# A maximum over partitions in a decoder step: from GpSimd's all-reduce to TensorE, VectorE and TensorE

**Profiler page.** One profiled execution on the slowest core, in us unless ns is written; L12 is line 12 of the kernel. 1 busy time (PEld: TensorE's weight loads), 2 busy tenths in 40 slices (PEclk: granted clock), 3 DMA queues, 4 the chain that ended last, 5 costly groups with the idle time before them and its releaser, 6 DMA issues.

```text
span 1248.6 us, 23962 instructions
## 1 busy us (share of the span) xinstructions
PE 1208.0 (97%) x9212; PEld 1088.3 (87%) x9212; DVE 799.0 (64%) x1347; ACT 511.9 (41%) x925; POOL 202.0 (16%) x342
## 2 busy tenths in 40 slices
PE   6999999989999899999999999999999999999998
PEld 6987877779997799999999877677899969999998
DVE  6577575675774776654556866756867567766442
ACT  5332432353352455643432324332544335665331
POOL 2252532410100000000012723225110000000000
PEclk9999999989999999999999999999999999999999
DMA  9625765753579555454575447557546793555452
GB/s 367 229 71 158 224 197 152 222 193 135 182 296 369 220 175 177 173 199 169 185 257 190 134 140 230 162 152 246 209 146 236 313 392 121 187 175 195 171 186 86
DMA packets 76912, 250.40 MB, mean 201 GB/s; under 512 B 11472, under 2 KB 46624, under 8 KB 56448
## 3 DMA queue, kind: packets, MB, share of 16 engines
q1 hardware_dynamic: 61408, 197.22, 44.8%
q0 software_dynamic: 13424, 45.47, 11.2%
q10 hardware_dynamic: 1968, 6.18, 1.3%
HBM read 241.60 MB, written 7.46 MB: 199 GB/s over the span
## 4 chain that ended last, share of the span: by engine, by line
PE 81%; DVE 7%; DMA 4%; ACT 3%; issue 3%; PEld 1%; POOLq 0%; POOL 0%; SPq 0%; DVEq 0%; ACTq 0%; PEldq 0%
PE ps L1493 51%; PE ps L1502 21%; DMA ring<-in_units 3%; PE ps L1773 2%; DVE ring_r L788 2%; PE ps L1936 1%; PEld ps L1493 1%; DVE ssn L1130 1%; PE ps L1733 1%; PE ps L1732 1%; DMA big<-in_pages 1%; ACT big_r L468 1%; ACT qkA L468 1%; DVE rB L811 1%; DVE xg_r L804 1%
## 5 line engine op out<-in xcount | busy, mean ns | idle before, releaser
L1493 PE MATMUL ps<-qkA_r,ring_r 128*128 128x264 f32 x880 | 253.3, 288 | 0.0
L1502 PE MATMUL ps<-wuq_b,latT 128*128 128x260 f32 x1024 | 251.0, 396 | 1.1 <-ACT sc L468 0.9
L1502 PEld LDWEIGHTS ps<-wuq_b,latT 128*128 128x128 f32 x1024 | 193.6, 195 | 47.1 <-issue 14.9
L389 POOL DMA_DIRECT2D big<-in_pages x256 | 138.6, 542 | 215.3 <-DVEq L752 185.0
L1493 PEld LDWEIGHTS ps<-qkA_r,ring_r 128*128 128x128 f32 x880 | 169.1, 192 | 0.0
L1493 PE MATMUL ps<-big_r,ring_r 128*128 128x264 f32 x512 | 145.5, 284 | 0.0
L788 DVE TENSOR_TENSOR ring_r<-ring,latT_r 128x2048 fp32r<-128x2048 f32 x41 | 94.0, 2292 | 55.2 <-ACT latT_r L468 54.3
L468 ACT ACTIVATE latT_r<-ring 128x2048 fp32r<-128x2048 f32 (+1 forms) x43 | 80.6, 1875 | 104.8 <-DMA ring<-in_units 104.8
L468 ACT ACTIVATE qkA<-ps 128x512 f32<-128x512 f32 x86 | 51.1, 594 | 150.5 <-PE ps L1502 145.2
L1493 PE MATMUL ps<-xg_r,latT_r 128*128 128x264 f32 (+1 forms) x384 | 110.2, 287 | 0.0
L1493 PE MATMUL ps<-qkA_r,latT_r 128*128 128x264 f32 x320 | 93.4, 292 | 9.3 <-DVE xg_r L804 9.0
(11 more groups left out here) (378 smaller groups left out, 2865.3 us busy)
## 6 DMA issues: line engine op xcount, KB each, us to landing
ring<-in_units SPq DMA_DIRECT2D x135, 1024.0 KB, 4.9
big<-in_pages POOLq DMA_DIRECT2D x256, 144.0 KB, 3.3
latT<-in_pages SPq DMA_DIRECT2D x256, 128.0 KB, 2.7
big<-in_units SPq DMA_DIRECT2D x12, 1024.0 KB, 9.8
mat<-in_mats POOLq DMA_DIRECT2D x2, 2048.0 KB, 12.1
mat<-in_units SPq DMA_DIRECT2D x4, 1024.0 KB, 8.8
xg<-in_memt SPq DMA_DIRECT2D x2, 1024.0 KB, 5.5
out_mk<-latT ACTq DMA_DIRECT2D x2, 1024.0 KB, 3.9
```

Source lines behind the costliest of these rows:

```text
L389: pool.dma_start(lat[:, s, pg, :], pages[bass.ds(at_page[pg] * DEPTH + l, 1), :, 256:544] .rearrange("a p n -> p (a n)")).then_inc(lat_in[ ...
L1493: ins = mm(out, a(i, k), b(j, k), start=first and k + n == 0, stop=last and k == KD - 1 and n == 2)
L1502: ins = mm(out, a, b, start=i == 0, stop=i == len(pairs) - 1)
```

**Old kernel.**

| what | before |
|---|---|
| time, median of 3 runs | 1247.49 us |
| the profiled execution: its own time | 1250.57 us |
| the profiled execution: its span in the trace | 1248.6 us |
| TensorE matmul (PE) busy | 1208.0 us, 97% |
| VectorE (DVE) busy | 799.0 us, 64% |
| ScalarE (ACT) busy | 511.9 us, 41% |
| GpSimd (POOL) busy | 202.0 us, 16% |
| PE in the chain that ended last | 81% |
| the page pairs' matmuls (line L1502) in that chain | 21% |

**Task.**

```python
past_lat = cache_mla_latent[page_table, l].reshape(n_dec, past, KV_RANK)      # KV_RANK = 256
past_kr  = cache_mla_krope[page_table, l].reshape(n_dec, past, QK_ROPE)       # QK_ROPE = 32
...
s = jnp.einsum('bqhd,bkhd->bhqk', qb, k, preferred_element_type=jnp.float32) * scale
s = jnp.where(mask[None, None], s, -jnp.inf)
p = jax.nn.softmax(s, axis=-1).astype(v.dtype)
return jnp.einsum('bhqk,bkhd->bqhd', p, v)
```

**Change tried.** GpSimd no longer takes part in the maximum. TensorE transposes the 128 x 4 partial maxima after pair 3; VectorE reduces the 4 x 128 result in PSUM and writes a 4 x 4 diagonal of the four maxima; TensorE multiplies a 4 x 128 block of ones by it after pair 4, which spreads the maxima over all partitions, and VectorE subtracts that PSUM tile from the scores. Exponents, sums and values move: VectorE's subtraction from pair 2 to pair 4, ScalarE's exponentials from pair 3 to pair 5, the values' products on TensorE and their sum on VectorE from pair 5 to pair 6. Behind the last sample the transpose goes between the first two tiles of the memory's keys. Two parts of GLA's output are joined into one, since a bank can no longer stay open over two pairs.

```diff
 # GpSimd
-                def maximum():
-                    wait_ge(sems["dec_max"], at["dec_max"].next())
-                    pool.partition_all_reduce(mx[:, :], mxp[:, :], P, bass.bass_isa.ReduceOp.max).then_inc(sems["dec_amax"], 1)
                 for b in range(1, B):
                     at_page = page_numbers(mybir.EngineType.Pool, b * PAGES)
                     wait_ge(sems["lat_used"], at["lat_used"].free())
                     load(at_page, b % 2, range(PAGES))
-                    maximum()
-                maximum()
 # ScalarE, keys()
-                        if b and pair == 3:
+                        if b and pair == 5:
                             exp(b - 1)
 # VectorE
+                def all_maxima():
+                    top = xs_max[0:H, :]
+                    freed(v.tensor_reduce(top, tile()[0:H, 0:P], AXX, ALU.max))
+                    step(v.tensor_scalar(mx[0:H, :], ident[0:H, 0:H], top, None, ALU.mult))
+                    tell("dec_all")
                 def exponents():
-                    wait("dec_amax")
-                    step(v.tensor_tensor(scw[:, :, :], scw[:, :, :], mx[:, :].unsqueeze(1).broadcast_to([P, S_PAGES, H]), ALU.subtract))
+                    freed(v.tensor_tensor(scw[:, :, :], scw[:, :, :], tile()[:, 0:H].unsqueeze(1).broadcast_to([P, S_PAGES, H]), ALU.subtract))
                     tell("dec_in")
 # VectorE, keys()
                         if n == 1 and b:
                             maxima(before)
-                        elif n == 2 and b:
-                            exponents()
                         elif n == 4 and b:
-                            sums(before)
                             if b < B - 1:
                                 key_queries(b + 1)
                                 rotary_queries(b + 1)
+                        elif n == 6 and b:
+                            sums(before)
                         fill(b, n)
...
+                        elif n == 3 and b:
+                            all_maxima()
+                            if mem:
+                                mem_low((0, 1, 2))
+                        elif n == 4 and b:
+                            exponents()
...
                         elif n == 5:
...
-                            if b:
-                                values(before)
...
                         elif n == 6:
+                            if b:
+                                values(before)
 # VectorE, behind the last sample
+                mem_keys(0, all_maxima)
                 exponents()
+                split_unit(hi_mk)
                 sums(last)
-                mem_keys(0)
-                split_unit(hi_mk)
                 mem_keys(1)
 # TensorE
+                def all_maxima():
+                    wait("dec_max")
+                    ready(nc.tensor.transpose(bank()[0:H, 0:P], mxp[:, :], ident))
+                def spread_maxima():
+                    wait("dec_all")
+                    ready(mm(bank()[:, 0:H], ones[0:H, :], mx[0:H, :], start=True, stop=True))
 # TensorE, keys()
                         pair(b, n)
                         if n == 0 and b:
                             rotary(b - 1)
+                        elif n == 3 and b:
+                            all_maxima()
+                        elif n == 4 and b:
+                            spread_maxima()
                         if n == 5:
...
-                            if b:
-                                values(b - 1)
...
+                        if n == 6 and b:
+                            values(b - 1)
                         fill(b, n)
 # TensorE, behind the last sample
                 rotary(last)
-                mem_keys(0)
+                mem_keys(0, all_maxima)
+                spread_maxima()
                 mem_keys(1)
                 values(last)
```

More of the change, by code:

```diff
@@ L98 @@
     ff_in=0, ff_done=0,
-    pooled_ready=0, dec_amax=0, km_sum=0, xq_sum=0,
+    pooled_ready=0, dec_all=0, km_sum=0, xq_sum=0,
 )
@@ L1201, in keys @@
                             scores(before)
[L1202 to L1205, removed]
+                        elif n == 3 and b:
[4 more added lines that the diff above has]
+                            exponents()
+                            if mem and l == 0:
                                 wait("mem_sq")
@@ L1210, in keys @@
                                 tell("ssum_ready")
-                            mem_low((3, 4, 5, 6, 7))
+                            if mem:
+                                mem_low((3, 4, 5, 6, 7))
                         elif n == 5:
@@ L1236, in _, with mem_keys @@
                     keys(b, b == last)
-                def mem_keys(i):
+                def mem_keys(i, between=None):
                     for c in range(2):
                         freed(v.tensor_tensor(kraw[:, 2 * i + c, :], tile()[:, 0:NM], rBm[:, 0:NM], ALU.mult))
+                        if between and c == 0:
+                            between()
                 scores(last)
@@ L1620, in update @@
                     ready(ins)
-                halves = []
                 def fill(b, n):
@@ L1665, in fill @@
                         ready(ins)
-                    elif part == 8:
+                    elif part == 9:
                         wait("att_ready")
                         wait("gla_state")
[L1669 to L1672, removed]
+                        t = bank()
+                        gla_out(t, 0)
+                        ready(gla_out(t, 1))
                     elif part == 10:
@@ L1835, in mem_keys @@
                         ready(tiles_of(u, tokens, a, NM, i + a == 0), a == 1)
+                        if between and a == 0:
+                            between()
                 rotary(last)
-                mem_keys(0)
+                mem_keys(0, all_maxima)
+                spread_maxima()
                 mem_keys(1)
```

**Predicted.** It took TensorE to carry most of the chain that ended last, in the page pairs. Terms -2 + 3 + 2.5 + 2 = +5.5 us, 4.5 us reaching the end: 1252 us, 1243 to 1260 in 8 cases of 10.

**Effect.** Slower: a run takes 4.8% more time than it did.

The kernel after takes 1305.99 us (median of four runs, 1304.21 to 1311.8) against 1246.76 us of before (four runs; the 1247.49 us above are the median of the first three): 1.048 times as long, with a 95% interval of 1.0453 to 1.0507. The prediction was 1252 us, with a range of 1243 to 1260. Some executions of a kernel run longer at a lower granted clock than its others; the ratios leave out those that are more than 1.5% above its fastest.

What follows compares the result with a forecast made beforehand.

Steps and rivals of the forecast that it cites:

- Most of these waits lie beside a busy TensorE, so I credit about 2 us.: Page pairs: dropping VectorE's 10.0 us all-reduce waits and ScalarE's 17.2 us before exponentials saves about 2 us whole run.
- An added pair costs about 0.3 us ... 3 us.: TensorE: 16 added transposes and 16 spreading products cost 4 to 5 us, some inside idle time, so 3 us.
- The values free a page slot one pair later ... 2 to 3 us.: Sample 6's page loads: no slack, VectorE frees the slot about 1.2 us later, adding 2 to 3 us over two layers.
- Over samples 3, 5 and 6 of both layers I estimate 2 us: After pair 4 TensorE waits for two VectorE instructions behind `fill`, partly coinciding with the page wait: 2 us.
- The strongest way to the other side: If 27.2 us of waits held back pairs and a third returns, against 4 us added: about 1242 us; faster: 0.18.

**Why the prediction was wrong.**

**The main cause.** The maximum's way through TensorE ties TensorE to VectorE, and that is 38 of the 59 us. With the all-reduce on GpSimd and only the later places kept, the kernel took 1267.9 us; with the maximum through TensorE, and GLA's output joined for it, 1306.0 us. Two ties make up most of it. One is the loop: TensorE waits for VectorE's partial maxima and then for its diagonal, with one pair of pages between. With both waits taken out of the changed kernel (constants go through the two products, so it leaves out the softmax's maximum) and everything else in place, it took 1289.5 us, so the loop is worth 16.5 us. The other is the tiles: each sample now sends two more tiles through four banks that VectorE empties in order, among its large `fill` parts. The kernel with the all-reduce on GpSimd, the later places and the joined output took 1271.9 us; with the same instructions written into a tile that was there anyway, 1273.8 us; the changed kernel without the two waits, which sends them through banks of their own, 1289.5 us: some 15 us. That this is the banks is concluded rather than isolated: the last two kernels also differ in where the two products stand and in who supplies the maximum, and the intervals of their ratios only just part (1.017 to 1.0311, 1.0314 to 1.0395). Waits for a bank are in the traces: 5.7 and 3.9 us in the changed kernel without the two waits, and 17.2 us when the same instructions, without waits, and the joined output were added to the kernel before, which has no such waits. The rest of the 15 us I could not locate. The joined output and the added instructions are the remaining 6 of the 38 us. The rest, some 20 us, are the later places of the exponentials and values (1267.9 against 1249.3 us before on the same chip: 18.6 us, ratio 1.0165).

**"Most of these waits lie beside a busy TensorE, so I credit about 2 us."** This was the credit for the all-reduce that goes. VectorE's 10.0 us of waits for it went, but ScalarE's wait before its exponentials stayed (17.9 us for 17.2); with the all-reduce kept and only the later places it was 25.9 us. No run shows a gain from dropping the all-reduce.

**"An added pair costs about 0.3 us ... 3 us."** This was the price of the added transposes and products. It is about right for the instructions: 2 us by the medians, though the intervals of the ratios allow up to some 1.5%. The step failed by what it left out: it counted the products' durations and not the two tiles, some 15 us. In the changed kernel without the two waits TensorE stood 5.7 us in two waits for a bank behind the last samples of the two layers alone.

**"The values free a page slot one pair later ... 2 to 3 us."** The later places alone cost 18.6 us, and the mechanism was only half of it. I looked at sample 6, the one sample in which the chain of layer 0 before ran through the page loads, and took the others to have slack. With the late places alone that chain runs through the page loads of four samples, and ScalarE waited 20.1 us for pages for 8.1 before: one pair was more than the slack of about half the samples. But TensorE did not pay at the transposes of the rotary keys, where I had put the price (5.0 us of waits for 4.5); it paid 12.0 us before the values' products, which waited for the exponentials. The prediction had no term for that wait, although the change leaves one pair between exponentials and values where there were two. In two of those eight waits ScalarE had not waited for pages, so late pages are not the whole of it.

**"Over samples 3, 5 and 6 of both layers I estimate 2 us" for the new loop.** This was TensorE's wait for VectorE's diagonal. The mechanism and the samples were right (these three hold 15.7 of the 19.4 us that TensorE waited before the spreading products), the size was not: 16.5 us, by the changed kernel without the two waits. In sample 3 alone TensorE waited 4.05 us and ran the next pair, at 1.2 GHz, in 3.83 us instead of 1.92. I let the page wait swallow most of this one, and gave no price to what follows it.

**The clock.** The prediction had no term for it. The mean granted clock fell from 0.985 to 0.967, at most 24 us of TensorE's time. For the loop it is not a cause beside the waits but part of their price: between the changed kernel with and without the two waits the clock went from 0.967 to 0.975; not granted were 0.033 x 1303.7 = 43.0 us against 0.025 x 1287.8 = 32.2 us, so up to 11 of those 16.5 us. But a part came without any wait: GLA's output joined in the kernel before, and nothing else changed, took 1257.5 us (ratio 1.0082), with TensorE busy 11.0 us longer at a clock of 0.976 and idle no longer than before.

**The strongest way to the other side** (1242 us, if ScalarE's and VectorE's waits had held back the pairs) did not happen: every kernel that was run with a part of the change in it was slower than before.

What stays open: the steps were measured in one order, and parts that hold the same engine need not add up; giving the transposed maximum one pair more room removed its wait and cost as much in pages (1309 us in the profiled execution). Products in unused columns of the pairs' own banks were not tried, since ScalarE and VectorE read those banks meanwhile. The Trainium skill, "PSUM — Partial Sum Buffer", section "PSUM bank collisions raise a hardware error", says that two different engines in the same bank and the same 32 partitions at once raise an error, also where they touch different columns; no run here shows it.

**What to carry to other kernels.**

Where an engine is 97% busy and its partners run ahead and behind it on a few buffers, ask of every added step which buffer it takes and whom it makes wait, and not only how long it lasts: 32 transposes and products of well under half a microsecond cost 38 us here. A wait of TensorE for an engine that also does large odd jobs in program order should have more than one stage of room (with one pair TensorE waited 19.4 us before the spreading products, with two hardly at all), but the room must not be taken from a release that others wait for; and a later release should be checked against the slack of every round, not of the one round where it already binds. Moving a small, off-path reduction from a little-used engine into the loop of the busiest ones needs more reason than its waits in the table.

**What the runs showed of the hardware.**

A pause of TensorE can be paid twice. In the changed kernel TensorE was granted its full 2.4 GHz (1.00) up to the wait of 4.05 us, and 1.2 GHz (0.50) in the 3.6 us from the end of it; a pair then took 3.83 us for 1.92. The Trainium skill, "TensorE: Matmul & The Clock Gate", section "What's actually happening", says the default state is throttled and activity releases the throttle; this stretch agrees with it. Behind the wait of 1.38 us in sample 6 nothing more was paid: the clock was 1.00 and the next pair took 1.95 us.

The granted clock also fell without a pause. In the kernel before with GLA's output joined, TensorE was busy without a gap from 108 to 120 us, through the joined output's small products and the pair behind them; the clock was 1.00 up to 116 us and 0.51 from 116 to 118, and that pair took 3.66 us. With the output in two halves and a pair between them, as before, it stayed at 1.00.

The same program does not get the same clock every time: four executions of the kernel with the all-reduce on GpSimd and the late places took 1261.9 us at a mean clock of 0.985 and 1270.1 to 1275.4 us at 0.978 to 0.971. The spread of 1% goes along with the clock, so a difference of half a per cent between two such kernels need not come from their code.
